# A hybrid encoder layer: smaller weight pieces with five under way, another order of work, and the transpose of the normalised input moved from TensorE to DMA

### Which function is being tuned?

```python
h    = RMSNorm_pre(x)                                   # x (T, 1024)
proj = h @ w_in                                         # columns [B_a|C_a|X_a|Z_a|qkv_pre|Z_g|a_dec|b_beta], 4104
y_a  = B_a * conv3_causal(C_a * X_a) * silu(Z_a)        # 512 channels
q,k,v = silu(conv4_causal(qkv_pre)); q,k L2-normalised  # 4 heads x 128
g = -exp(A_log) * softplus(a_dec + dt_bias); beta = sigmoid(b_beta)
S_t = exp(g_t) (I - beta_t k_t k_t^T) S_{t-1} + beta_t k_t v_t^T
o_t = q_t^T S_t / sqrt(128)
y_g = RMSNorm_head(o) * silu(Z_g)
y   = x + RMSNorm_post(concat(y_a, y_g) @ w_out)        # w_out 1024 x 1024
```

### What was edited?

- The columns of `w_in` are cut into eight blocks of 512 instead of four of 1024, and laid out on the host so that each piece (still 128 x 1024 fp32, 512 KB) holds two 128-row groups of one such block. A block of columns is now complete after four pieces. VectorE converts each piece in two instructions.
- Five pieces are under way instead of three. The two more staging buffers share their memory with `S32`, `ov`, `rr`, `zv`, `rv` and one `mixG`; the first writers of these wait for the last conversion.
- The eight transposes on TensorE and the copy on ScalarE are gone. SyncE issues one `dma_start_transpose` per tile from `hb` to `hT`. Whoever reads `hT` or writes `hb` waits for its completion.
- All slots and ranks have other values, and `HEAD` can shift the token stage of the first blocks.

```diff
 LOAD = {
-        "wc": (-61.1, -50.75, ..., -8.2, -3.1, 2.45, 4.7, ..., 51.75, 55.35)}
+        "wc": [-78.35, -74.9, -64.95, -50.75, -42.05, -34.25, -33.85, -31, -28.2, -18.35, -17.1, -3.55, -1.65, -0.4, 1.9, 3.95, ..., 59.55, 62.6]}
...
+HEAD = {"block": [0.25, 0, 0], "token": [-2.75, -15.25, 0.25], "tile": [0, 0, 0, 0, 0]}
+TAIL = {"block": [0, 0], "token": [0, 0], "tile": [0, 0, 0, 0, 0]}
...
-WBLK = [2, 3, 1, 0]
+WBLK = [5, 6, 7, 3, 4, 1, 2, 0]
+NSTG = 5
...
-TOKENS = {"xsq": (-5.25, 1, 3), "hb": (13.25, 5.25, 6), "xt": (17.75, 2.5, 0), "hT": (19.25, 3, 3),
+TOKENS = {"xsq": (-7, 0.5, 4), "hb": (11.5, 5.75, 6), "xt": (6.75, 7.25, 8), "gu": (32.75, 0.75, 6),
...
             if i < 32:
-                c0, k = WBLK[i // 8] * 1024, i % 8
-                return w_in[k * 128:(k + 1) * 128, c0:c0 + 1024], w_in_bf[:, k, c0:c0 + 1024], k
+                c0, k = WBLK[i // 4] * 512, 2 * (i % 4)
+                return w_in[i], w_in_bf[:, k:k + 2, c0:c0 + 512], k
...
         def wstage(i):
-            return [xres[:, 0, :], xres[:, 1, :], yt[:]][i % 3]
+            return [xres[:, 0, :], xres[:, 1, :], yt[:], stA[:], stB[:]][i % NSTG]
...
# SyncE
+                elif st == "xt":
+                    w.wait_ge(s["hb"], first_tile(b) + x + 1)
+                    if b >= 2:
+                        w.wait_ge(s["ring"], used(b - 2))
+                    e.dma_start_transpose(out=hT[b % 2][:, :, x * 128:(x + 1) * 128], in_=hb[:]).then_inc(s["d_hT"], 16)
...
# TensorE
-                if st == "xt":
-                    w.wait_ge(s["hb"], first_tile(b) + x + 1)
-                    out = bank(st, b, x)[:].bitcast(BF16)
-                    for k in range(8):
-                        ins = e.transpose(out=out[:, k * 128:(k + 1) * 128], in_=hb[:, k * 128:(k + 1) * 128],
-                                          identity=ident[:])
-                    ins.then_inc(s["ring"], 1)
...
-                    w.wait_ge(s["wcv"], 8 * WBLK.index(c // 8) + 8)
-                    w.wait_ge(s["hT"], first_tile(b) + ntile(b))
+                    w.wait_ge(s["wcv"], 8 * WBLK.index(c // 4) + 8)
+                    w.wait_ge(s["d_hT"], 16 * (first_tile(b) + ntile(b)))
...
# ScalarE
-                    if b:
-                        w.wait_ge(s["ring"], taken("xt", b - 1, ntile(b - 1) - 1))
+                    w.wait_ge(s["d_hT"], 16 * first_tile(b))
...
-                elif st == "hT":
-                    w.wait_ge(s["ring"], taken("xt", b, x))
-                    e.copy(out=hT[b % 2][:, :, x * 128:(x + 1) * 128],
-                           in_=bank("xt", b, x)[:].bitcast(BF16).rearrange("p (k i) -> p k i", k=8)).then_inc(s["hT"], 1)
...
# VectorE
                 elif st == "hb":
                     w.wait_ge(s["rstd1"], b + 1)
-                    if x:
-                        w.wait_ge(s["ring"], taken("xt", b, x - 1))
+                    w.wait_ge(s["d_hT"], 16 * (first_tile(b) + x))
```

More of the change, by code:

```diff
@@ L51 @@
 LOAD = {
[L52 to L56, removed]
+        "wc": [-78.35, -74.9, -64.95, -50.75, -42.05, -34.25, -33.85, -31, -28.2, -18.35, -17.1, -3.55, -1.65, -0.4, 1.9, 3.95, 6.55, 7.45, 8.75, 8.75, 12.05, 13.85, 15.3, 16.2, 17.45, 17.55, 18.15, 19.4, 20.05, 27.1, 29.25, 29.3, 38.6, 41.85, 48.55, 51.5, 51.8, 54.5, 59.55, 62.6]}
@@ L58 @@
+FIRST = {"s0": (67, 8), "sbs": (68.5, 5), "s3x": (80.75, 0), "osx": (82.25, 7), "so": (81, 7)}
+HEAD = {"block": [0.25, 0, 0], "token": [-2.75, -15.25, 0.25], "tile": [0, 0, 0, 0, 0]}
+TAIL = {"block": [0, 0], "token": [0, 0], "tile": [0, 0, 0, 0, 0]}
+PAIRS = {"q": [0, 2.25, 4.25, 12, 18, 20.25], "g": [6.75, 8.25], "z": [6.25, 13.75], "c": [22.25, 27.75],
+         "x": [26.5, 32], "b": [31.5, 47.5]}
 CHUNK = {"q": [20, 22, 24, 26, 16, 18], "g": [28, 30], "z": [12, 14], "c": [4, 6], "x": [8, 10], "b": [0, 2]}
@@ L60 @@
 QCH = [4, 6, 8, 10, 0, 2]
-WBLK = [2, 3, 1, 0]
-TOKENS = {"xsq": (-5.25, 1, 3), "hb": (13.25, 5.25, 6), "xt": (17.75, 2.5, 0), "hT": (19.25, 3, 3),
-          "gu": (30.75, 2, 6), "dec": (34, 1.25, 1), "dexp": (34, 6, 6), "xrs": (7.75, 16.25, 2),
-          "ab": (21.75, 15.75, 2), "abe": (24.25, 10, 5), "gexp": (28.75, 2.25, 4), "gg": (29, 9, 1),
-          "tiny": (28.75, 0, 8), "egx": (31.25, 4.25, 7)}
+WBLK = [5, 6, 7, 3, 4, 1, 2, 0]
+NSTG = 5
+TOKENS = {"xsq": (-7, 0.5, 4), "hb": (11.5, 5.75, 6), "xt": (6.75, 7.25, 8), "gu": (32.75, 0.75, 6),
+          "dec": (34.5, 0.5, 7), "dexp": (32.75, 4.5, 7), "xrs": (5.75, 12.25, 7), "ab": (23, 5, 3),
+          "abe": (27.25, 18, 6), "gexp": (27.5, 6.25, 1), "gg": (29.25, 17, 1), "tiny": (30.5, 19.5, 6),
+          "egx": (30.25, 8.5, 0)}
@@ L68 @@
 SINGLE = ("xrs", "ab", "abe", "gexp", "gg", "tiny", "egx")
-AFTER = {"mm1": (0.25, 5), "ev": (2, 6), "hin": (1, 4), "hout": (5.25, 4), "tap": (2.25, 7), "conv0": (4, 5),
-         "conv1": (4.25, 1), "silu": (7, 0), "xtap": (0.5, 7), "xconv": (3.25, 1), "mixa": (8.25, 5),
-         "uh": (35.75, 5), "tq": (22, 5)}
+AFTER = {"mm1": (0.25, 5), "ev": (1.75, 7), "hin": (-1.75, 5), "hout": (2.5, 5), "tap": (3, 2), "conv0": (4, 5),
+         "conv1": (4.25, 0), "silu": (6.75, 3), "xtap": (2, 7), "xconv": (3, 8), "mixa": (5.5, 7), "uh": (61.75, 5),
+         "tq": (45, 8)}
@@ L74 @@
 START = 47
[L75 to L98, removed]
+INVERSE = {"qsq": (-7.4, 1), "kv": (-1.25, 8), "ksq": (0.4, 3), "nrm": (0.3, 7), "gtn": (2.25, 3), "kk": (-0.7, 7),
+           "gts": (5.55, 4), "kd": (3.9, 6), "vs": (4.4, 4), "q0": (6.5, 8), "kq": (9.05, 0), "t0": (8.6, 0),
+           "q0t": (8.5, 0), "p0": (9.7, 6), "attn": (9.8, 1), "fa": (9.75, 4), "mg": (23.65, 7), "mge": (22.5, 8),
+           "mx": (28.95, 8), "mxe": (26.85, 2)}
@@ new lines @@
+INVERSE1 = {"qsq": (-1.75, 0), "kv": (-5.85, 8), "ksq": (1.85, 3), "nrm": (2.2, 5), "gtn": (3.3, 3), "kk": (5.05, 7),
+            "gts": (5.6, 4), "kd": (4.95, 4), "vs": (4.35, 4), "q0": (6.7, 4), "kq": (6.8, 2), "t0": (11.75, 0),
+            "q0t": (6.95, 0), "p0": (6.05, 6), "attn": (8.5, 2), "fa": (13.25, 6), "mg": (25.75, 4),
+            "mge": (24.9, 8), "mx": (27, 8), "mxe": (25.65, 2)}
+LEVEL = {"lv": (10, 11.75, 14, 18.25, 21.5, 23), "lve": (12, 13.25, 17.75, 20.25, 20.75, 21.25)}
+LEVEL1 = {"lv": (10.25, 12.25, 13.75, 18, 20, 22.5), "lve": (8.25, 14, 15, 18.5, 21, 21.75)}
@@ new lines @@
+RECUR = {"s1k": (25, 8), "r": (25.6, 8), "s1q": (31.35, 5), "ov": (33, 4), "s2": (30.75, 4), "z": (31.25, 8),
+         "s3": (32.85, 6), "os": (34, 6), "sbf": (34.15, 6), "osq": (36.65, 0), "osr": (35.5, 4), "ff": (36.65, 3),
+         "fin": (42.35, 8), "mix": (41.5, 8), "out0": (45.85, 2), "out1": (46.35, 6), "ysq0": (46.5, 7),
+         "ysq1": (47.25, 6), "yss": (46.9, 1), "yrs": (44.2, 5), "yn": (48.6, 3), "yadd": (45.55, 1),
+         "yst": (44.95, 0)}
+RECUR1 = {"s1k": (25.75, 8), "r": (24.35, 2), "s1q": (31.1, 1), "ov": (34, 6), "s2": (29.5, 4), "z": (33.4, 4),
+          "s3": (36.05, 3), "os": (37.6, 6), "sbf": (36.25, 6), "osq": (37.5, 6), "osr": (39.5, 4), "ff": (39.4, 3),
+          "fin": (42.15, 2), "mix": (40.6, 2), "out0": (44.35, 7), "out1": (44.6, 0), "ysq0": (41.55, 1),
+          "ysq1": (42.6, 6), "yss": (46.1, 2), "yrs": (44.4, 2), "yn": (50.05, 7), "yadd": (50.65, 1),
+          "yst": (42.25, 1)}
@@ L121, in stage_order, with edge @@
         add(at, 9, "wc", i)
-        if i + 3 < 40:
-            add(at, 9.1, "wl", i + 3)
+        if i + NSTG < 40:
+            add(at, 9.1, "wl", i + NSTG)
     for stage, (slot, rank) in FIRST.items():
         add(slot, rank, stage, 0)
+    def edge(kind, i, n):
+        if i < len(HEAD[kind]):
+            return HEAD[kind][i]
+        return TAIL[kind][i - n] if i >= n - len(TAIL[kind]) else 0
     for b in range(nb):
-        p0 = 2 * SLOTS * (b - 1)
+        p0 = 2 * SLOTS * (b - 1) + edge("token", b, nb)
         if b:
@@ L135, in stage_order @@
                     add(p0 + slot + step * j, rank, stage, b, j)
-        x0 = 2 * SLOTS * b
+        x0 = 2 * SLOTS * b + edge("block", b, nb)
         def after(slot, what, stage, x):
@@ L159, in stage_order @@
     for t in range(2 * nb - 1):
-        a = SLOTS * t + START
+        a = SLOTS * t + START + edge("tile", t, 2 * nb - 1)
         for stage, (slot, rank) in (INVERSE1 if t % 2 else INVERSE).items():
@@ L192, in build_program @@
     prm_d = din("prm", [128, P_TOT])
-    w_in = din("w_in", [D, DP])
+    w_in = din("w_in", [32, 128, 1024])
     w_ab = din("w_ab", [128, 8, 8])
@@ L249, in build_program @@
             ring.append((x[0], i, x[1]))
-        elif st in ("xt", "ab", "tiny", "dec"):
+        elif st in ("ab", "tiny", "dec"):
             ring.append((st, i, x))
@@ L290, in build_program @@
         mixA = [sb("mixA%d" % i, [128, 4, NT], BF16) for i in range(2)]
-        mixG = [sb("mixG%d" % i, [128, 4, 128], BF16) for i in range(2)]
         abx = sb("abx", [128, 2, 4])
@@ L326, in build_program @@
         yv = sb("yv", [64, 4, 64], BF16)
[L327 to L331, removed]
+        stA = sb("stA", [128, D])
+        stB = sb("stB", [128, D])
```

(58 more changed lines are left out.)

### What does the profiler show before the change?

One profiled execution on the slowest core, in us unless ns is written; L12 is line 12 of the kernel. 1 busy time (PEld: TensorE's weight loads), 2 busy tenths in 40 slices (PEclk: granted clock), 3 DMA queues, 4 the chain that ended last, 5 costly groups with the idle time before them and its releaser, 6 DMA issues.

```text
span 1914.1 us, 67013 instructions; the slowest of 8 cores (1885.3 to 1914.1 us)
## 1 busy us (share of the span) xinstructions
PE 1734.5 (91%) x22397; PEld 1342.6 (70%) x22397; DVE 1575.2 (82%) x3859; ACT 1258.7 (66%) x2749; POOL 908.3 (47%) x1485
## 2 busy tenths in 40 slices
PE   0179999999999999999999999999999999999973
PEld 0167777777777777777777777777777777777751
DVE  2377888888888888888888889888888888888872
ACT  0156667776677767776777777776677777777641
POOL 0033455445555455455554555445554555544541
PEclk9999999999999999999999999999999999999986
DMA  9961222212221222222222222222222222221113
GB/s 174 181 170 54 60 68 68 68 35 57 68 68 48 67 68 68 68 46 48 66 69 56 64 68 68 68 48 51 62 68 57 57 68 68 68 64 40 35 46 72
DMA packets 40816, 131.60 MB, mean 69 GB/s; under 512 B 4640, under 2 KB 10144, under 8 KB 40480
## 3 DMA queue, kind: packets, MB, share of 16 engines
q1 hardware_dynamic: 31120, 93.24, 16.9%
q0 software_dynamic: 9360, 34.08, 11.4%
HBM read 91.52 MB, written 35.79 MB: 67 GB/s over the span
## 4 chain that ended last, share of the span: by engine, by line
PE 62%; DVE 12%; issue 12%; ACT 6%; DMA 4%; POOL 1%; DVEq 1%; ACTq 0%; POOLq 0%; SPq 0%
PE ps_pP L559 29%; PE ps_pO L757 6%; PE ps_pT L757 6%; DVE sb_accq L959 4%; DMA sb_xres<-w_in 4%; PE ps_pP L588 3%; ACT sb_accq L819 3%; PE ps_pL L646 3%; PE ps_pP L550 2%; PE ps_pT L661 2%; PE ps_pL L651 1%; ACT sb_pre L809 1%; DVE sb_acc L983 1%; DVE sb_S L1063 1%; PE ps_pS L699 1%
## 5 line engine op out<-in xcount | busy, mean ns | idle before, releaser
L559 PE MATMUL ps_pP<-sb_hT,sb_w_in_bf 128*128 128x256 bf16 (+1 forms) x8448 | 1013.7, 273 | 30.7 <-ACT sb_sza L842 14.4
L559 PEld LDWEIGHTS ps_pP<-sb_hT,sb_w_in_bf 128*128 128x128 bf16 x8448 | 785.7, 98 | 136.8 <-issue 43.7
L959 DVE SCALAR_TENSOR_TENSOR sb_accq<-sb_pre,sb_prm,sb_accq 128x256 f32<-128x256 f32 (+1 forms) x1188 | 509.0, 496 | 45.3 <-ACT sb_accq L819 42.4
L860 ACT CAST sb_pq<-ps_pL 128x512 bf16<-128x512 f32 (+1 forms) x325 | 176.2, 542 | 37.5 <-PE ps_pL L651 22.7
L819 ACT ACTIVATE sb_accq<-sb_pre,sb_prm 128x256 f32<-128x256 f32 (+1 forms) x396 | 178.1, 498 | 17.1 <-POOL sb_pre L1153 1.5
L809 ACT COPY sb_pre<-ps_pP 128x512 f32<-128x512 f32 (+1 forms) x198 | 116.5, 588 | 85.8 <-PE ps_pP L559 85.5
L1211 POOL TENSOR_TENSOR sb_qsq<-sb_qkvT 128x512 bf16<-128x512 bf16 x65 | 67.8, 1042 | 190.9 <-ACT sb_qkvT L826 190.9
L1259 POOL TENSOR_TENSOR sb_rstd<-sb_va,sb_pw 128x1 f32<-128x1 f32 x65 | 36.1, 556 | 247.9 <-DVE sb_va L1095 247.9
L864 ACT CAST sb_yv<-ps_pL 64x256 bf16<-64x256 f32 x65 | 23.8, 366 | 181.2 <-PE ps_pL L668 181.2
L1034 DVE TENSOR_TENSOR sb_tm<-ps_pT,sb_tm 128x256 bf16<-128x256 f32 x260 | 109.1, 420 | 24.2 <-PE ps_pT L661 22.8
L826 ACT ACTIVATE sb_qkvT<-sb_accq 128x512 bf16<-128x512 f32 (+1 forms) x198 | 124.9, 631 | 5.4 <-DVE sb_accq L959 5.4
(11 more groups left out here) (176 smaller groups left out, 3659.5 us busy)
## 6 DMA issues: line engine op xcount, KB each, us to landing
sb_xt<-xp SPq DMA_DIRECT2D x32, 1024.0 KB, 7.3
sb_xres<-xp POOLq DMA_DIRECT2D x64, 512.0 KB, 6.0
yp<-sb_xres SPq DMA_DIRECT2D x64, 512.0 KB, 3.0
sb_xres<-w_in SPq DMA_DIRECT2D x22, 512.0 KB, 8.2
sb_yt<-w_in SPq DMA_DIRECT2D x10, 512.0 KB, 8.6
sb_xres<-w_out SPq DMA_DIRECT2D x5, 512.0 KB, 5.9
sb_yt<-w_out SPq DMA_DIRECT2D x3, 512.0 KB, 4.1
sb_xres<-sg SPq DMA_DIRECT2D x4, 256.0 KB, 6.4
```

The costliest lines, as they stand in the source:

```text
L559: ins = e.matmul(bank(kind, b, k)[:, hf * nt(b):(hf + 1) * nt(b)], lhsT=w_in_bf[:, kk, c * 128:(c + 1) * 128], rhs=hT[b % 2][:, kk, 0:nt(b ...
L860: e.copy(out=pq[x % 2][:, 0:n].rearrange("p k h i -> p (k h i)"), in_=pL[:, 0:256 * n]).then_inc(s["lqe"], 1)
L959: e.scalar_tensor_tensor(out=av[:, c], in0=pv[:, c, :, j:j + ln], scalar=cqw_t[:, c0 + c, j:j + 1], in1=av[:, c], op0=ALU.mult, op1=ALU.ad ...
```

### How fast was the old version?

| | before |
|---|---|
| time, median of 3 (lowest to highest), us | 1914.0 (1912.76 to 2102.46) |
| time of the profiled execution, us | 1915.69 |
| its span on the slowest core, us | 1914.1 |
| spans of the 8 cores, us | 1885.3 to 1914.1 |
| TensorE busy | 1734.5 us, 91% |
| VectorE busy | 1575.2 us, 82% |
| ScalarE busy | 1258.7 us, 66% |
| GpSimd busy | 908.3 us, 47% |
| DMA moved | 131.60 MB, 69 GB/s over the span |

### What was predicted before the run?

The prediction took TensorE to bound the middle and the weight stream the front. From 1914 us it subtracted 32 for transposes, 3 for the PSUM ring and 22 for the front, giving 1857; it predicted 1860 us, range 1825 to 1915.

### What happened to the run time?

Run time went down by 4.0%.

| | before | after |
|---|---|---|
| time, median, us | 1913.7 | 1836.0 |
| span of the profiled execution, us | 1914.1 | 1834.9 |
| first projection starts, us | 89.8 | 45.4 |
| last weight piece converted, us | 146.6 | 118.4 |
| weight stream, 12 to 60 us | 187 GB/s | 276 GB/s |

The kernel is faster: the ratio is 0.9595, 95% interval 0.9577 to 0.9614, that is 78 us. (In a few executions one half of the chip ran at a lower clock: the ratios and their intervals leave these out, the medians do not.) The length of a block is the distance between the first normalised tiles of two blocks 17 blocks apart, divided by 17: (1324.07 - 411.99) / 17 before, (1313.42 - 419.23) / 17 after.

The account below looks back on a forecast made before the run.

Parts of the forecast that it names:

- the front: While weights load: earlier first projection, with most of its 40 us lost again waiting for later blocks; a gain of 22 us.
- the transposes: Middle: eight transposes per tile leave TensorE, 32 us over 65 tiles, plus perhaps 3 us for the ScalarE copy's PSUM turn.
- the tail: End of the kernel: left at zero gain.
- The step that failed at the front: Weight stream at the front: 20 MB at 186 GB/s still need about 113 us, with the DMA engines taken as full.
- The start of the projections: Front: 14 conversions instead of 25 ahead of the first projection, so a start near 50 us instead of 89.8.
- the last conversion: Front: last output weights converted at about 120 us instead of 146.6 us.
- the PSUM banks: Middle: without the 1.02 us ScalarE copy, one turn of the shared PSUM ring goes, perhaps 3 us.
- The way to a slower kernel: Middle: transfers over some 8 us stall VectorE and SyncE, 5 us per block, about 2015 us; slower given 0.17.

### Why was the prediction right, and where its steps were wrong?

The forecast was 1860 us, in a range of 1825 to 1915 us; the kernel took 1836 us. The direction and the two places were right, but the front was put at 22 us and gave 40, the transposes at 35 and gave 17 to 19, and the new order in the middle and the tail at nothing and gave 17 and 6. That the sum of the middle came out right was luck.

**The main cause.** Half of the gain, 40 of 79 us, is at the front, and the largest single piece of it is the rate of the weight stream on the slow cores. Before, `w_in` had 4104 columns in DRAM, so its rows lay 16416 bytes apart, which is 64 x 256 + 32: each row began 32 bytes further off a 256-byte boundary than the row above it. With the pieces laid out contiguously and nothing else changed, the kernel before took 1888.6 us instead of 1914.4, and its stream rose from 187 to 260 GB/s; with only the pitch made 16384 bytes it took 1891.7 us against 1913.2, at 264 GB/s. Which boundary counts was not tried. And the pitch was not the whole condition: in the same execution of the kernel before, one of the eight cores read the same rows at 267 GB/s and ended at 1885.3 us, while six read at 184 to 188 GB/s and the slowest ended at 1914.1 us. With contiguous pieces in the old kernel all eight read at 259 to 271 GB/s. The next piece is the depth: with three pieces under way instead of five the new kernel took 1848.3 us instead of 1836.0.

The Trainium skill's page "DMA: Bandwidth & Descriptors", section "How a descriptor splits into AXI transactions", says that a read which starts off a 256-byte boundary begins at the boundary below it, and that the unused bytes still cost beats. By that rule a 4 KB segment would cost at most 7 more beats of 32 bytes on 128, an estimate of 5%. The measured rate on the slowest core was 29% lower (187 against 264 GB/s): direction as on the page, size far beyond it, and the measurement decides. Such a cost would also fall on every core, and one core read at 267 GB/s, so this rule does not explain the difference; its cause stays open.

**The step that failed at the front.** The prediction took 186 GB/s as what the DMA engines can give, because their busy share was 1.01, and so held the new kernel to 113 us for 20 MB and to a gain of 22 us. The share only said that a transfer was always in progress. The new layout made each transfer shorter (with the pitch alone changed, 5.5 us to landing instead of 8.4), and the stream ran at 276 GB/s. The start of the projections, forecast near 50 us, came at 45.4; the last conversion, forecast at about 120 us, came at 118.4. That date was right although the rate behind it was wrong, because the new order takes the last pieces later, at slot 62.6 instead of 55.35 of the list that sets the order of all work. This is also why the gain was 40 and not 22 us: the last conversion came 28 us earlier and stood 7.25 slots later in the work, and at 53.65 / 38 = 1.41 us a slot (a block is 38 slots) that is another 10 us, an estimate that was not tried by itself.

**The step on the transposes.** It counted 35 us: 32 for 65 tiles on TensorE and 3 for the PSUM banks. With the transposes put back alone the new kernel took 1854.7 us, so they were worth 17 to 19 us. TensorE's busy time per block fell by only 0.61 us (52.58 to 51.97 us), where two transposes at 0.46 us were counted as 0.92 us or more, and 0.11 us of new idle time appeared. Why it fell by less was not settled.

**What was not foreseen.** With the transposes still on TensorE, the new kernel's block was about 0.55 us shorter, or 17 us over the run: TensorE's idle time per block went from 1.19 to 0.52 us. The layout is not the reason, as by itself it left the block at 53.65 us, nor are the five stages, as with three the new kernel's block took 52.57 us; the new order is what remains, which is argued and not shown. The prediction gave the order nothing in the middle. So its 35 us for the middle, against 32.6 measured, were right in sum and wrong in their parts. Which of the moved slots did it was not tried. The tail, put at zero, gave 6 us.

**The way to a slower kernel.** The prediction named one: over 8 us from `hb` to the landing of the transfer, about 2015 us. The transfer took 3.0 us, so in the new kernel it did not happen. But it is real. In the old order, with the second transfer of each block behind a waiting store and a load of 1 MB in SyncE's list, it was issued 8.5 us after its `hb` was ready and landed another 6.8 us later; TensorE waited 12 us in each block and the kernel took 2316 us. With both transfers moved ahead of that store it took 1923.2 us, no gain on 1913.2: on the slowest core short waits for the transfers and the lower clock after them cost about 0.6 us a block, an estimate, more than the 0.5 us that the transfers save. In the new kernel the transfers pay, in an order that leaves room for them: the new one writes `hb` at slot 11.5 instead of 13.25, waits for it on SyncE ahead of stores, and reads `hT` 7.7 us after the second `hb` starts.

Together, in medians: 26 us for the layout (in the old kernel), 12 for five stages, 17 to 19 for the transposes (both in the new kernel), and about 21 left for the order and the blocks of four pieces, of which 17 lie in the middle. The parts were measured in different surroundings, so the sum is a rough one.

### What carries over to other kernels?

A DMA share near 1 says that transfers are always under way, not that they move what they could: compare GB/s between stretches and between cores, and look at the pitch and alignment of the DRAM rows before taking a rate as the limit. When work moves from an engine to a transfer, its place in the issuing engine's list decides when it is issued and, behind a large load, also how long it takes (6.8 instead of 3.0 us here); put it ahead of everything there that waits for late results, and leave its reader several microseconds. In a part that one engine bounds, count on the busy time that really leaves it, and check it by putting the work back alone.

### What did the runs show of the hardware?

- Rows of 4 KB read from DRAM at a pitch of 16416 bytes came at 187 GB/s on the slowest core, at a pitch of 16384 bytes at 264 GB/s, contiguous at 260 GB/s, with three transfers of 512 KB under way on each of 8 cores. With the pitch of 16416 bytes one core read at 267 GB/s all the same.
- A transposing transfer of 128 x 1024 bf16 within SBUF landed 3.0 us after its issue (median of 65), among ordinary loads and stores. Issued right behind a load of 1 MB, one took 6.8 us. While one was under way the DMA engines moved 210 GB/s at a busy share of 1.10, with a load 332 GB/s at 1.11.
- After a wait of TensorE of 1.29 us in the middle of full work, the granted clock was 0.57 on average over the next 4 us, a loss of about 1.7 us on top of the wait. In the old order such waits and the clock after them cost about 14 us on the slowest core between 400 and 1700 us, an estimate from 9.0 us of waits and three stretches of 25 us at 0.93; the transfers save about 12 us there, at 0.5 us a block.
